# The last of 32 experts taken out of the loop: half-block loads, column halves, biases added there, and the closing norm bank by bank

**Profiler page.** The page is one execution under the profiler, slowest core; times in us unless marked ns, Lnnn a source line. Parts: engine busy times, 40 slices in busy tenths (PEclk is TensorE's granted clock), DMA queues, the critical chain, the costliest instruction groups (busy, mean ns, idle before and its releaser), DMA issues.

```text
span 1379.1 us, 16859 instructions
## 1 busy us (share of the span) xinstructions
PE 1317.1 (96%) x6898; PEld 695.4 (50%) x6898; DVE 419.0 (30%) x774; ACT 359.6 (26%) x561; POOL 26.9 (2%) x66
## 2 busy tenths in 40 slices
PE   8899999999999999999999999999999999999995
PEld 7799989999888333333333333333333332333331
DVE  5744565666533111211121112111121111211112
ACT  4556556764533111111111112111111111111111
POOL 1000000000010000000000000000000000000000
PEclk9899999999999999999999999999999999999998
DMA  8253544544668799999999999999999999999994
GB/s 271 75 184 126 180 150 146 186 162 159 223 248 347 313 427 430 426 427 428 428 430 428 429 429 428 429 429 428 428 429 428 430 428 429 429 428 429 428 427 183
DMA packets 63183, 470.96 MB, mean 341 GB/s; under 512 B 6565, under 2 KB 6782, under 8 KB 38558
## 3 DMA queue, kind: packets, MB, share of 16 engines
q1 hardware_dynamic: 61692, 469.54, 82.7%
q0 software_dynamic: 240, 0.66, 0.2%
q10 hardware_dynamic: 1202, 0.08, 0.1%
HBM read 469.21 MB, written 1.05 MB: 341 GB/s over the span
## 4 chain that ended last, share of the span: by engine, by line
PE 67%; DMA 26%; DVE 3%; ACT 2%; issue 1%; SPq 0%; ACTq 0%; DVEq 0%
DMA ring<-in_w_gu 26%; PE bank L1214 21%; PE bank L1481 19%; PE bank L1511 12%; PE bank L1425 3%; PE bank L1442 2%; PE bank L1347 1%; PE bank L1434 1%; PE bank L1249 1%; PE bank L1502 1%; PE bank L1473 1%; DVE halves L811 1%; PE bank L1494 1%; ACT halves L572 1%; DMA b_r<-in_b_router 1%
## 5 line engine op out<-in xcount | busy, mean ns | idle before, releaser
L1481 PE MATMUL bank<-ring,mat 128*64 128x512 f32 x2048 | 462.1, 599 | 25.0 <-DMA ring<-in_w_gu 25.0
L1481 PEld LDWEIGHTS bank<-ring,mat 128*64 128x64 f32 x2048 | 138.9, 137 | 327.9 <-issue 269.0
L1214 PE MATMUL bank<-hi,halves 128*128 128x256 f32 x1280 | 234.9, 284 | 2.6 <-DVE lo L835 1.7
L1511 PE MATMUL bank<-ring,work_t 128*64 128x512 f32 x1024 | 226.8, 595 | 0.0
L759 ACT ACTIVATE work<-work 128x512 f32<-128x512 f32 x32 | 20.1, 629 | 719.2 <-DVE work L1128 719.2
L1214 PEld LDWEIGHTS bank<-hi,halves 128*128 128x128 f32 x1280 | 201.1, 192 | 3.6 <-DVE lo L835 2.3
L1214 PE MATMUL bank<-lo,halves 128*128 128x256 f32 x640 | 181.0, 283 | 0.0
L1128 DVE TENSOR_SCALAR work<-bank 128x512 f32<-128x512 f32 x32 | 22.1, 692 | 460.3 <-PE bank L1481 460.3
L811 DVE TENSOR_TENSOR halves<-raw,halves 128x2048 fp32r<-128x2048 f32 x56 | 126.3, 2289 | 58.0 <-ACT halves L572 58.0
L1511 PEld LDWEIGHTS bank<-ring,work_t 128*64 128x64 f32 x1024 | 71.6, 137 | 131.8 <-issue 129.3
L1214 PEld LDWEIGHTS bank<-lo,halves 128*128 128x128 f32 x640 | 122.7, 192 | 0.1
(11 more groups left out here) (243 smaller groups left out, 876.1 us busy)
## 6 DMA issues: line engine op xcount, KB each, us to landing
ring<-in_w_gu SPq DMA_DIRECT2D x128, 2048.0 KB, 39.7
ring<-in_w_dn SPq DMA_DIRECT2D x64, 2048.0 KB, 40.3
raw<-in_w_in SPq DMA_DIRECT2D x16, 2048.0 KB, 7.8
raw<-in_wkv_x SPq DMA_DIRECT2D x4, 2048.0 KB, 8.7
raw<-in_w_branch_m SPq DMA_DIRECT2D x2, 2048.0 KB, 7.8
raw<-in_w_branch_d SPq DMA_DIRECT2D x2, 2048.0 KB, 8.6
raw<-in_w_out SPq DMA_DIRECT2D x2, 2048.0 KB, 7.8
raw<-in_wq_x SPq DMA_DIRECT2D x2, 2048.0 KB, 8.7
```

Of the source, the lines that this page charges most:

```text
L1214: last = pe.matmul(out, still(a, kk), moving(b, kk), start=kk + a + b == 0, stop=kk == KC - 1 and a == 1)
L1481: last = pe.matmul(dst[half * CAP:(half + 1) * CAP, :], xg[:, 2 * j + k, :], ring[:, slots[j], c:c + HALF], start=False, stop=j + k == 4, ...
L1511: last = pe.matmul(tbank[half * CAP:(half + 1) * CAP, :], work_t[:, c * P + h * CAP:c * P + (h + 1) * CAP], ring[:, slots[4 + h], c * D + ...
```

**Timings so far.**

| what | value |
|---|---|
| median of 3 runs | 1381.4 us (1381.07 to 1382.49) |
| the profiled execution | 1380.9 us, span 1379.1 us |
| TensorE matmul, busy | 1317.1 us (96%) |
| VectorE, ScalarE, busy | 419.0 us, 359.6 us |
| DMA in the experts' stage | 9 tenths busy or more, 427 to 430 GB/s in nearly every slice |
| gate and up of the last expert: last block landed, matmuls end | 1349.4 us, 1353.1 us |
| product for the last expert's activations (VectorE) ends | 1354.8 us |
| down product | 1356.8 to 1363.9 us |
| last scatter | 1364.7 to 1366.7 us |
| first and second store issued | 1372.2, 1373.5 us |
| DMA of weights falls idle | about 1356 us |

**Computes.**

```python
h   = mixer(rmsnorm(x));  x = x + h            # mLSTM and differential attention
x   = x + cross_attention(rmsnorm(x), rmsnorm(mem))
t   = rmsnorm(x)                                # 256 tokens x 1024
logits = t @ w_r + b_r                          # 32 experts
top_v, top_i = top_k(logits, 4); top_w = softmax(top_v)
combine = sum(one_hot(top_i, 32) * top_w[..., None])
for e in range(32):
    gu = t @ w_gu[e] + b_gu[e]                  # 1024 x 2048
    gate = minimum(gu[:, :1024], 7.0);  up = clip(gu[:, 1024:], -7.0, 7.0)
    y = ((up + 1) * gate * sigmoid(1.702 * gate)) @ w_dn[e] + b_dn[e]     # 1024 x 1024
    acc = acc + combine[:, e][:, None] * y
out = rmsnorm(x + acc) * norm_final
```

**Modification.** The last expert is written out behind the loop, which now holds 30 experts behind one. Its fourth gate-and-up block and its second down block are loaded as two halves each, and TensorE begins with a half when that one is in. Its down product goes to two banks by column halves, so that the first half is copied out and scattered by itself. The gather of a 33rd expert, which nobody used, is gone. The down biases are spread over four groups of 32 partitions and are added in the last expert, behind its first block and the scatter, as eight matmuls in two turns with a wait after each. The weight of the closing norm has a place of its own now and is loaded before the experts. The closing work moves into the branch of the last pass that runs: ScalarE squares a bank while VectorE multiplies another by the norm weights, and the root is applied to the products afterwards, tile by tile. The number of passes is read before the loop.

```diff
 D_HEADS, D_DH = 8, 64
 X_HEADS, X_DH = 4, 256
 E, TOP_K = 32, 4
-LEAD = E % GROUP
+LEAD = 1
+ROUNDS = (E - LEAD - 1) // GROUP
 TURNS = GROUP * EXPERT_BLOCKS // SLOTS
...
+        def close_passes(eng, n_most, experts, finish, before=0):
+            if before == PASSES - 1:
+                finish(before)
+                return
+            with eng.If(n_most < (before + 1) * CAP + 1):
+                finish(before)
+            with eng.If(n_most > (before + 1) * CAP):
+                experts(before + 1)
+                close_passes(eng, n_most, experts, finish, before + 1)
...
             block_done(sp, BLOCKS.index(("qx", 1)))
             load_block(1, 8, 2)
+            sp.wait_ge(df_h, D_HEADS)
+            sp.dma_start(fin_gain[:, :],
+                         norm_final.rearrange("(l d) -> l d", l=1).to_broadcast([P, D])).then_inc(fin_gain_in, 16)
...
+            def load_tail(before, j):
+                slot = slot_of(before, E - 1, j)[0]
+                src = gu[:, E - 1, j, :] if j < 4 else dn[:, E - 1, j - 4, :]
+                for part, done in ((0, tail_half[j // 4]), (1, w_loaded[slot])):
+                    cols = slice(part * KC * BLK // 2, (part + 1) * KC * BLK // 2)
+                    sp.dma_start(ring[:, slot, cols], src[:, cols]).then_inc(done, 16)
+            def wait_slot(before, e, j):
+                done = e + before * E
+                if j == 1:
+                    sp.wait_ge(u_ready, done - 1)
+                elif j == 3:
+                    sp.wait_ge(y_ready, done - 1)
+                elif j in (0, 2):
+                    sp.wait_ge(w_used, (done - 1) * (EXPERT_BLOCKS - 2) - (1 if j == 0 else 0))
+                else:
+                    sp.wait_ge(w_used, done * (EXPERT_BLOCKS - 2) - (3 if j == 4 else 2))
             def stream(before):
-                for e in range(LEAD):
-                    for j in range(EXPERT_BLOCKS):
-                        if before or EXPERT_BLOCKS * e + j >= SLOTS:
-                            load_again(before, e, e, j)
-                if not before:
-                    sp.wait_ge(biased, 1)
-                    sp.dma_start(fin_gain[:, :],
-                                 norm_final.rearrange("(l d) -> l d", l=1).to_broadcast([P, D])).then_inc(fin_gain_in, 16)
-                with sp.Fori(0, (E - LEAD) // GROUP) as i:
-                    for q in range(LEAD, LEAD + GROUP):
-                        for j in range(EXPERT_BLOCKS):
-                            load_again(before, i * GROUP + q, q, j)
+                skipped = 0 if before else SLOTS
+                rounds, period = ROUNDS if before else ROUNDS - 1, GROUP * EXPERT_BLOCKS
+                with sp.Fori(0, rounds) as i:
+                    for b in range(skipped, skipped + period):
+                        e, j = divmod(b, EXPERT_BLOCKS)
+                        wait_slot(before, i * GROUP + e, j)
+                        load_block(i * GROUP + e, slot_of(before, e, j)[0], j)
+                for b in range(skipped + rounds * period, E * EXPERT_BLOCKS):
+                    e, j = divmod(b, EXPERT_BLOCKS)
+                    wait_slot(before, e, j)
+                    if e == E - 1 and j in (3, 5):
+                        load_tail(before, j)
+                    else:
+                        load_block(e, slot_of(before, e, j)[0], j)
...
             n_most = sp.value_load(most_i[0:1, 0:1], min_val=0, max_val=T)
-            for p in range(1, T // CAP):
+            for p in range(1, PASSES):
                 with sp.If(n_most > p * CAP):
                     stream(p)
             for t in range(TT):
                 sp.wait_ge(out_ready, t + 1)
+                if t == 1:
+                    sp.wait_ge(scaled_act, 1)
                 sp.dma_start(out[0, t * P:(t + 1) * P, :], nat(OUT)[:, t, :]).then_inc(stored, 16)
...
                 pool.wait_ge(bias_made, 1 + q // 2)
-            pool.wait_ge(df_h, D_HEADS)
-            pool.dma_start(bdn, b_dn[0]).then_inc(bias_in, 16)
+            for q in range(4):
+                pool.dma_start(bdn[q * E:(q + 1) * E, :], b_dn[0, :, q * 2 * P:(q + 1) * 2 * P]).then_inc(bias_in, 16)
             choose(slice(0, 1))
             selectors(0, 1)
...
-            experts(0)
-            act.wait_ge(route_done, 1)
-            n_most = act.value_load(most_i[0:1, 0:1], min_val=0, max_val=T)
-            for p in range(1, T // CAP):
-                with act.If(n_most > p * CAP):
-                    experts(p)
-            for b in range(3):
...
+            def finish(last):
+                for b in range(4):
+                    act.wait_ge(summed, b + 1)
+                    if b % 2:
+                        act.wait_ge(banks_scaled, b)
+                    act.activation(work[:, b, :], bank[b][:, :], ACT.Square,
+                                   accum_out=stat[:, 16 + b:17 + b]).then_inc(banks_squared, 1)
+                    if b >= 2:
+                        t = b - 2
+                        act.wait_ge(norm_var, NORM_VAR["final", 0] + 1 + t)
+                        act.activation(stat[:, 20 + t:21 + t], stat[:, 20 + t:21 + t], ACT.Sqrt).then_inc(norm_std, 1)
+                act.wait_ge(out_root, 2)
+                act.activation(nat(OUT)[:, 1, 0:HALF], nat(OUT)[:, 1, 0:HALF], ACT.Copy,
+                               scale=stat[:, 21:22]).then_inc(scaled_act, 1)
+            n_most = experts(0)
+            close_passes(act, n_most, experts, finish)
...
+                    expert_start(bass.ds(e, 1), e + (made + 1), bass.ds(e + 1, 1))
                     gathered(e + (made + 2))
-                    dve.wait_ge(y_ready, n)
+                    dve.wait_ge(y_ready, e + (made + 1))
                     dve.tensor_copy(y_sb, tbank[:, :]).then_inc(y_done, 1)
-                dve.wait_ge(added, (before + 1) * E)
+                expert_start(slice(E - 1, E), made + E, None)
+                half = BLK // 2
+                dve.wait_ge(y_half_ready, before + 1)
+                dve.tensor_copy(y_sb[:, 0:half], gbank[:, 0:half]).then_inc(y_first, 1)
+                dve.wait_ge(y_ready, made + E)
+                dve.tensor_copy(y_sb[:, half:BLK], ubank[:, 0:half]).then_inc(y_done, 1)
+            def finish(last):
+                def gained(b):
+                    dve.wait_ge(summed, b + 1)
+                    h = b % 2
+                    if not h:
+                        dve.wait_ge(banks_squared, b + 1)
+                    dve.tensor_tensor(nat(OUT)[:, b // 2, h * HALF:(h + 1) * HALF], bank[b][:, :],
+                                      fin_gain[:, h * HALF:(h + 1) * HALF], ALU.mult).then_inc(banks_scaled, 1)
+                def mean_of(t):
+                    dve.wait_ge(banks_squared, 2 * t + 2)
+                    c = slice(20 + t, 21 + t)
+                    dve.tensor_tensor(stat[:, c], stat[:, 16 + 2 * t:17 + 2 * t], stat[:, 17 + 2 * t:18 + 2 * t],
+                                      ALU.add).then_inc(sum_made, 1)
+                    dve.wait_ge(sum_made, t + 1)
+                    dve.tensor_scalar(stat[:, c], stat[:, c], 1.0 / D, EPS, ALU.mult, ALU.add).then_inc(norm_var, 1)
+                dve.wait_ge(fin_gain_in, 16)
+                for b in (1, 0, 3):
+                    gained(b)
+                mean_of(0)
+                gained(2)
+                dve.wait_ge(norm_std, NORM_VAR["final", 0] + 1)
+                dve.reciprocal(stat[:, 20:21], stat[:, 20:21]).then_inc(out_root, 1)
+                dve.wait_ge(out_root, 1)
+                dve.wait_ge(banks_scaled, 4)
+                dve.tensor_scalar(nat(OUT)[:, 0, :], nat(OUT)[:, 0, :], stat[:, 20:21], None, ALU.mult).then_inc(out_ready, 1)
+                mean_of(1)
+                dve.wait_ge(norm_std, NORM_VAR["final", 0] + 2)
+                dve.reciprocal(stat[:, 21:22], stat[:, 21:22]).then_inc(out_root, 1)
+                dve.wait_ge(out_root, 2)
+                dve.tensor_scalar(nat(OUT)[:, 1, HALF:D], nat(OUT)[:, 1, HALF:D], stat[:, 21:22], None,
+                                  ALU.mult).then_inc(out_ready, 1)
...
             dve.wait_ge(route_done, 1)
             n_most = dve.value_load(most_i[0:1, 0:1], min_val=0, max_val=T)
             experts(0)
-            for p in range(1, T // CAP):
-                with dve.If(n_most > p * CAP):
-                    experts(p)
-            r = nat(OUT)[:, TT - 1, HALF:D]
-            link(dve.tensor_copy(r, bank[3][:, :]))
-            link(dve.tensor_tensor_reduce(out=work[:, 3, :], in0=r, in1=r, scale=1.0, scalar=0.0, op0=ALU.mult,
-                                          op1=ALU.add, accum_out=stat[:, 19:20]))
-            dve.wait_ge(norm_sq, len(NORM_SQ) + 1)
-            sums = stat[:, 16:20].rearrange("p (t h) -> p t h", h=2)
-            link(dve.tensor_tensor(stat[:, 20:22], sums[:, :, 0], sums[:, :, 1], ALU.add))
-            inverse_root("final", 0, slice(20, 22), slice(20, 22), D)
-            dve.wait_ge(fin_gain_in, 16)
-            for t in range(TT):
```

(168 more changed lines are left out.)

61 lines of the change are left out of this document (25 added, 36 removed).

**Outcome.** The kernel now needs 0.53% less time.

The changed kernel takes 1375.11 us (median of 5 runs, 1373.82 to 1375.27) against 1381.4 us (median of 5, 1380.53 to 1383.12): a ratio of 0.9947, 95% interval 0.9935 to 0.9958. The profiled execution took 1373.97 us with a span of 1371.8 us, 7.3 us less than the span before. In a later round one execution of the kernel before took 1898.0 us at a mean granted clock of 0.652; it is left out of every ratio.

A forecast was written before the change was run, and what follows sets the result against it. The experts' stage was taken as bound by the weight stream (DMA at 427 to 430 GB/s). Terms of 1.2 - 0.3 + 0 + 0.4 - 0.3 + 0.8 + 1.0 = 2.8 us, with a few tenths 3.3 us, gave 1378.1 us, range 1375.4 to 1380.7.

The forecast's parts named there:

- TensorE's lighter first expert: First expert, without the biases: lets the weight stream become dense sooner, a gain of a few tenths of a us.
- The tail: From the last gate-and-up block's landing at 1349.4 us to the end: 29.7 us, the second thing that can move the end.
- The closing norm by banks: End of the kernel: last scatter to last product takes 5.8 us instead of 6.8 us, a gain of 1.0 us.
- The norm weight's 1.2 us: Weight stream: 0.5 MB at 428 GB/s costs 1.2 us, gained by loading it in idle DMA time before the experts.
- The half-block against the biases: Last expert: gate product ends 1.1 us earlier by the half-block, eight bias matmuls cost 1.1 us; nearly cancel, 0.
- The dropped gather: Last expert: of its 1.87 us only 0.4 us stood before the transposes, a gain of 0.4 us.
- the narrow products: Down product of the last expert: stays near 7.1 us, with perhaps 0.3 us more for the narrow matmuls.
- Copy and scatter: Behind the last down product: second copy shrinks, together 2.0 instead of 2.8 us, a gain of 0.8 us.
- The strongest case for slower: Last expert and end: biases with waits cost 3 us, new branches another 3 us, giving 1384 us; chance of slower 0.06.

**Why the prediction was right in its direction and wrong in its size.**

The kernel became 6.3 us faster (1381.4 to 1375.1 us) where 3.3 us were forecast. The main cause is two things that the sum held too small or not at all. First, the stream of weights becomes dense earlier, because the down biases left the first expert: in the profile before, DMA idled 4.0 us there. With the biases left out of the old kernel, and nothing else changed, it took 2.3 us less (ratio 0.9982), and the last expert started 4.1 us earlier counted from the first. In their new form the biases can stand in the first expert as well: moved back there they left the time at 1374.6 us. Second, TensorE jumps over one body of further passes instead of three at the end: with nothing else changed the old kernel took 3.4 us less (0.9976), and the changed kernel with three jumps put back took 2.5 us more.

In the two profiles the 7.3 us of span sum up so:

- 5.5 us before the last expert starts: 4.0 us of DMA idle at the stream's start, of which a fallen clock made 1.7 us; 1.2 us of the norm weight; 0.6 us not assigned; less 0.3 us, as the first release came later.
- 2.5 us from the jumps: from the last expert's start to the end the old kernel took 44.3 us, with one jump 41.9 us.
- 2.2 us from the rest of the tail, as the changed kernel with the useless gather kept, where the clock held, took 39.7 us. They are 0.4 us before the down product, 0.9 us of copy and scatter and 1.9 us of the closing norm, less 0.3 us up to the gate product and less 0.7 us by which the stores were done later behind their issue.
- Less 2.9 us that the fall of the clock took back (42.6 us in the changed kernel).

Step by step:

- The prediction gave "a few tenths" to TensorE's lighter first expert. That was the failed step: the term measured 4.0 us. The biases were priced there as if only their own time counted and could be absorbed. The ring was full, so the second load hung on the second release. The gap between the two releases was 8.9 us and a block fills 4.9 us. Put back in their old form the biases made the gap 7.2 us; in the new form, on four groups of 32 partitions at once, 5.3 us, which cost nothing (1374.6 us). Part of the term may be chance: 1.7 of the 8.9 us came from a clock that fell in the first expert, which it did in five of the ten profiled kernels, two of them with no bias there.
- The tail was read off the chain of waits: last scatter, closing norm of 6.8 us, stores. That failed as well, as the sum has no term for the jumps, which were worth 2.5 us. The chain ended in VectorE's last product, but SyncE, with its stores done, waited a further 1.2 us for TensorE's sequencer, in jumps of 3.4, 4.8 and 4.9 us begun at 1365.5 us. While they end last nothing of a faster closing norm can show; in the old kernel without its biases that wait was 3.0 us. With one jump the stores were also done sooner, 2.3 instead of 3.9 us behind their last issue; why is not shown. The Trainium skill (Runtime: NRT & Kernel Launch, section Instruction fetch mechanics) says that a taken branch whose target lies outside the fetched window forces a fetch before execution goes on; by that rule, jumps over a whole written-out pass are slow and fewer of them is the cure. The trace agrees in the durations, 3.4 to 4.9 us each over bodies of that kind; no run changed a body's length.
- The closing norm by banks was put at a gain of 1.0 us. The time from last scatter to last product fell by 1.9 us (6.8 to 4.9 us). With the old order restored in the changed kernel it was 5.6 us, so the banks hold 0.7 us of it. The other 1.2 us had been read as branches; most of them were ScalarE's load of the number of passes, which the change moves ahead of the loop. The 0.7 us did not reach the end: with the old order the kernel took 1373.7 us and had the same span.
- The norm weight's 1.2 us was right in the stream: put back there, with the first release unmoved, it started the last expert 1.5 us later. The kernel's time did not show it (1374.05 us).
- The half-block against the biases, summed to 0, was right: from the last expert's start to the gate product's clip went 16.7 us before, 17.0 us after. Both sizes were smaller than the 1.1 us given to each. With the biases back in the first expert that stretch took 16.7 us, so in the last one they cost 0.3 us. The halves spared TensorE a wait of some 1.2 us, but the gate product came only some 0.4 us sooner, since with halves it is complete after three quarters of the block instead of half. These two are estimates from the rows; no run took the halves out.
- The dropped gather, put at a gain of 0.4 us, was wrong in sign in the profile. It had kept TensorE busy while VectorE worked. Without it the array idled 2.38 us, its clock fell to 1.2 GHz, and the down product took 9.56 instead of 7.1 us. With the gather kept it took 7.13 us, so the narrow products cost nothing by themselves either, where 0.3 us had been allowed. The 0.4 us came even so: from the clip to the down product went 5.35 us before and 4.96 us with the gather kept, as it stood in nobody's way any more. The kernel's time does not settle the sign: 1373.9 us with the gather kept, from 1372.5 to 1375.2 us.
- Copy and scatter, put at a gain of 0.8 us by 2.0 instead of 2.8 us, was right: from the end of the down product to the end of the scatter went 2.8 us before, 1.9 us after.

The strongest case for slower did not come: the biases and their two waits took 1.8 us in the last expert instead of 3 us, and the new branches shortened the end.

**What to carry to other kernels.**

Where loads hang on the release of slots, compare the gap between the first releases with the time that one transfer fills: in these runs work that widened the gap beyond it delayed the whole stream, and work within it was free. At the end of a program look at what every engine's sequencer still does, jumps over long bodies above all, before shortening the arithmetic: the closing barrier's waits name it, the chain of compute does not. And see what a removed piece of useless matrix work kept warm.

**What the runs showed of the hardware that was not expected.**

A jump over a pass that does not run took TensorE 3.3 to 5.8 us (with three in a row the median was 4.8 us in each of three kernels), a branch whose body ran 0.08 us. ScalarE and VectorE took 0.05 and 0.06 us for their jump in the changed kernel; what makes the difference is not shown.

The granted clock fell to half for a few us at two places, in some executions and not in others: in the first expert (its first block in 5.77 us or 5.31 us instead of 3.65 us, in the kernel before only behind the biases) and behind the idle 2.38 us of the last. There it fell in five of six profiled kernels that have this idle time and in none of four that fill it with the gather. The changed kernel with the gather kept ran at 1372.5 and 1375.2 us with mean clocks of 0.991 and 0.987, so falls of the clock go with most of the spread between its executions.

Eight bias products on four groups of 32 partitions took 1.4 us of matmul time; four of twice the width on one group took 3.7 us. The Trainium skill (TensorE: Matmul & The Clock Gate, section Part 3: Packing small matmuls — row/col tiling) has it that small matmuls at different tile positions run concurrently in one array; the trace agrees with that, two stretches of 0.71 us each against one of 3.69 us for the same sums.
